# A convolution mixer's input product computed by seven products of half blocks for sixteen of its 24 weight blocks

### What is the reference?

```python
def short_conv_mixer(h, w_in, conv_w, conv_b, w_out):
    bg, cg, xv = jnp.split(h @ w_in, 3, axis=-1)
    u = dwconv3(cg * xv, conv_w, conv_b)        # three taps along the tokens
    return (bg * u) @ w_out

x = x + g1 * short_conv_mixer(rmsnorm(x, norm1_g) * (1 + sc1) + sh1, ...)
x = x + g2 * (square(relu(h2 @ mlp_w1)) @ mlp_w2)
# the second layer: latent attention, then an MLP of the same form
```

### Which lines change?

Blocks 8 to 23 of the input product are taken in pairs, eight units. With A the two weight blocks as 2x2 quarters and B the activations as 2x2 (feature tiles even and odd, tokens in halves), each unit computes the 2x2 result in seven products of 128x512 instead of eight. GpSimd makes four sums of weight quarters for each unit in the two raw buffers themselves and the low parts of the seven weight operands; ScalarE makes their high parts and copies three products out of PSUM; VectorE adds them back. The activations' four sums `t1` to `t4` are made once: GpSimd adds high and low parts of `h` to whole rows (`whole_rows`), VectorE subtracts them and makes the low parts. These forms lie partly in the buffer of `x`, so `x` is loaded from HBM a second time after the last unit, and the output product's first two units take their weights from the same ring of ten slots. The order of the modulation rows and of the loads changes with it.

```diff
+IN_ORDER = ("p1", "p5", "p6", "p3", "p7", "p2", "p4")
+IN_FULL = 6
+IN_COPY, IN_ADD = {"p1": 1, "p5": 2, "p6": 3}, {"p3": 1, "p7": 2}
+T_FORMS = ("t1", "t3", "t4", "t2")
+C_RING, C_FIRST = 10, 4
+C_RUNS = [(u, PRODUCT[p][0], C_FIRST + 14 * u + 2 * i) for u in range(IN_UNITS) for i, p in enumerate(IN_ORDER)]
+for _j in range(RING_OUTS):
+    C_RUNS += [(IN_UNITS + _j, q, C_FIRST + 14 * IN_UNITS + 4 * _j + q) for q in (0, 2)]
+C_OF = {(u, key): i for i, (u, key, _) in enumerate(C_RUNS)}
+C_SLOTS = 14 * IN_UNITS + 4 * RING_OUTS
...
+        raw_pair = new("w0_raw", [P, 2, WSLOT])
+        w_raw = [[raw_pair[:, s, :] for s in range(RINGS[0][1])]]
...
+        t_x = at("t_x", [P, 2, 2, 4, HALF], G0 + KT * N * 4, F32R)
...
-            load(FIRST_INS)
-            load(FIRST_INS + 1)
-            for s in range(2, BLOCKS_IN):
-                load_mod(FIRST_MODS + s)
-                if FIRST_INS + s < BLOCKS_IN + ahead:
-                    load(FIRST_INS + s)
+            for b in range(FIRST_INS, START + 4):
+                load(b)
+            mods_in = iter(range(FIRST_MODS + 2, FIRST_MODS + BLOCKS_IN))
+            for u, n in ((2, 4), (3, 2), (4, 2), (5, 4), (6, 2), (7, 2)):
+                for _ in range(n):
+                    load_mod(next(mods_in))
+                load(START + 2 * u)
+                load(START + 2 * u + 1)
+            for _ in range(4):
+                load_mod(next(mods_in))
+            load(B_OUT)
+            load(B_OUT + 1)
+            load_mod(next(mods_in))
+            load(B_OUT + 2)
+            load(B_OUT + 3)
+            full(sp, ("in", BLOCKS_IN - 1))
+            for j in range(KT):
+                sp.dma_start(x[:, j, :], T["x_t"][:, j, :]).then_inc(x_loaded[j], 16)
+            load_mod(next(mods_in))
             for j in range(KT):
...
+            def whole_rows(pair, odd):
+
+                j = 2 * pair + odd
+                if pair >= 2:
+                    pool.wait_ge(cond_or_low_ready, T_LOW0 + pair - 1)
+                else:
+                    pool.wait_ge(h_lo_done, j + 1)
+                    pool.wait_ge(row_or_form_summed, FIRST_SUMS.index(("scale", 4 + 2 * pair)) + 1)
+                pool.tensor_tensor(t_rows[pair % 2][:, 2 * odd:2 * odd + 2, :].rearrange("p s n -> p (s n)"), h[:, 0, j, :].bitcast(F32),
+                                   h[:, 1, j, :].bitcast(F32), ALU.add).then_inc(ones_or_whole_set, 1)
+
+            def conv_lo(i):
+                pool.wait_ge(c_hi, i + 1)
+                to, raw = c_run(i, 1)
+                pool.tensor_tensor(to, raw, c_run(i, 0)[0].bitcast(F32), ALU.subtract).then_inc(c_lo, 1)
+
+            def conv_unit(u):
+
+                a11, a12, a21, a22 = (raw_quarter(q) for q in range(4))
+                first, made = C_OF[u, "a11"], 4 * u
+                for r in range(2):
+                    _, loaded, k = raw_of(START + 2 * u + r)
+                    pool.wait_ge(loaded, k)
+                if u:
+                    pool.wait_ge(c_lo, first)
+                else:
+                    full(pool, ("in", FIRST_INS + 2))
+                pool.tensor_tensor(sum_pair[:, :, :], a21, a22, ALU.add).then_inc(c_sum, 1)
+                pool.wait_ge(c_sum, made + 1)
+                pool.tensor_tensor(a21, a11, a21, ALU.subtract).then_inc(c_sum, 1)
+                conv_lo(first)
+                pool.wait_ge(c_lo, first + 1)
+                pool.wait_ge(c_sum, made + 2)
+                pool.tensor_tensor(a11, sum_pair[:, :, :], a11, ALU.subtract).then_inc(c_sum, 1)
+                conv_lo(first + 1)
+                pool.wait_ge(c_lo, first + 2)
+                pool.wait_ge(c_sum, made + 3)
+                pool.tensor_tensor(sum_pair[:, :, :], a12, a11, ALU.subtract).then_inc(c_sum, 1)
+                for i in range(2, 7):
+                    conv_lo(first + i)
+
+            for pair in range(2):
+                for odd in range(2):
+                    whole_rows(pair, odd)
+            pool.wait_ge(h_lo_done, KT)
+            split_lo(pool, FIRST_INS)
+            split_lo(pool, FIRST_INS + 1)
+            split_lo(pool, FIRST_INS + 2)
+            whole_rows(2, 0)
+            whole_rows(2, 1)
+            split_lo(pool, FIRST_INS + 3)
+            whole_rows(3, 0)
+            whole_rows(3, 1)
+            for u in range(IN_UNITS):
+                conv_unit(u)
+            for i in range(C_OF[IN_UNITS, 0], len(C_RUNS)):
+                conv_lo(i)
+            for b in range(B_OUT + RING_OUTS, B_MLP0):
                 split_lo(pool, b)
 
...
+            def conv_high(i):
+
+                u, key, pos = C_RUNS[i]
+                before = pos + 1 - C_RING
+                if before < C_FIRST:
+                    full(act, ("in", FIRST_INS + (1, 2, 3)[(pos >= 8) + (pos >= 10)]))
+                else:
+                    act.wait_ge(c_used, before + 1 - C_FIRST)
+                if u >= IN_UNITS:
+                    _, loaded, k = raw_of(B_OUT + u - IN_UNITS)
+                    act.wait_ge(loaded, k)
+                elif key in C_SUMS:
+                    act.wait_ge(c_sum, 4 * u + C_SUMS.index(key) + 1)
+                else:
+                    for r in range(2):
+                        _, loaded, k = raw_of(START + 2 * u + r)
+                        act.wait_ge(loaded, k)
+                to, raw = c_run(i, 0)
+                act.activation(to, raw, ACT.Copy).then_inc(c_hi, 1)
+
+            def copy_product(u, p):
+
+                x_bank, _, z_bank, _ = in_banks(u)
+                act.wait_ge(in_full, IN_FULL * u + IN_ORDER.index(p) + 1)
+                if u:
+                    if p == "p1":
+                        full(act, ("in", START + 2 * u - 2))
+                    else:
+                        act.wait_ge(bias_or_sum_set, ADDED0 + 2 * u - (p == "p6"))
+                to, bank = {"p1": (p1_copy, x_bank), "p5": (p5_copy, z_bank), "p6": (u2_copy, x_bank)}[p]
+                act.activation(to[:, :], bank, ACT.Copy).then_inc(cond_or_copy_act, 1)
...
+            next_run = 5
+            for u in range(IN_UNITS):
+                if u and START + 2 * u - 2 < 3 * KT:
+                    for f in range(3, KT):
+                        if (START + 2 * u - 2 <= 3 * f < START + 2 * u):
+                            keep_factor(f)
+                for p in IN_ORDER:
+                    if p in IN_COPY:
+                        copy_product(u, p)
+                    if next_run < len(C_RUNS):
+                        conv_high(next_run)
+                        next_run += 1
             for j in range(KT):
-                if j < KT - 1:
-                    act.wait_ge(h_free, j + 1)
-                else:
-                    split_hi(BLOCKS_IN - 1 + ahead)
-                    full(act, ("in", BLOCKS_IN - 1))
+                act.wait_ge(in_full, IN_FULL * (IN_UNITS - 1) + IN_ORDER.index("p2" if j % 2 else "p6") + 1)
                 freed(act, ("in", 3 * j + 2))
                 act.activation(h[:, 0, j, :], v32[:, j, :], ACT.Copy).then_inc(h_hi_done, 1)
+            full(act, ("in", BLOCKS_IN - 1))
+            split_hi(B_OUT + RING_OUTS)
             whole, late = late_before(1)
...
-            for s in range(FIRST_INS, BLOCKS_IN):
-                wide_unit(("in", s), s, free=h_free if s == BLOCKS_IN - 1 else None)
+            for s in range(FIRST_INS, START):
+                wide_unit(("in", s), s)
+
+            def in_product(u, p):
+
+                even, odd = ("in", START + 2 * u), ("in", START + 2 * u + 1)
+                x_bank, y_bank, z_bank, _ = in_banks(u)
+                weight, f = PRODUCT[p]
+                out = {"p2": y_bank, "p5": z_bank, "p3": z_bank}.get(p, x_bank)
+                run = C_OF[u, weight]
+                pe.wait_ge(c_lo, run + 1)
+                if p == "p1":
+                    fill(odd)
+                elif p == "p5":
+                    fill(even)
+                elif p == "p4":
+                    pe.wait_ge(bias_or_sum_set, ADDED0 + 2 * u + IN_ADD["p7"])
+                elif p in ("p6", "p3", "p7"):
+                    pe.wait_ge(cond_or_copy_act, COPIED0 + 3 * u + IN_COPY[{"p6": "p1", "p3": "p5", "p7": "p6"}[p]])
+                for pair in range(KT // 2):
+                    if u == 0 and f in T_FORMS:
+                        pe.wait_ge(cond_or_low_ready, T_LOW0 + {(2, "t3"): 5, (2, "t4"): 5, (3, "t3"): 6, (3, "t4"): 7}.get((pair, f), pair + 1))
+                    w, at_w = c_slot(run, pair // 2), pair % 2 * P
+                    for n, (a, b) in enumerate(TERMS):
+                        ins = pe.matmul(out, w[:, a, at_w:at_w + P], in_form(f, b, pair), start=p in ("p1", "p2", "p5") and pair + n == 0,
+                                        stop=pair == KT // 2 - 1 and n == 2, skip_group_check=True)
+                        if behind[0]:
+                            ins.then_inc(c_used, 1)
+                            behind[0] -= 1
+                behind[0] = 2
+                if p == "p4":
```

(154 more changed lines are left out.)

152 lines of the change are left out of this document (96 added, 56 removed).

### What did one profiled run look like?

How to read it: one execution, slowest core, us unless ns; L and a number is a source line. 1 busy time by engine, 2 the same in 40 slices (tenths; PEclk the granted TensorE clock), 3 DMA queues, 4 the chain that set the end, 5 groups by cost and what they waited for, 6 DMA issues and landing times.

```text
span 1433.5 us, 19283 instructions; the slowest of 8 cores (1428.5 to 1433.5 us)
## 1 busy us (share of the span) xinstructions
PE 1408.5 (98%) x7412; PEld 1214.3 (85%) x7412; DVE 831.9 (58%) x1201; ACT 521.6 (36%) x967; POOL 512.4 (36%) x483
## 2 busy tenths in 40 slices
PE   6999999999999999999999999999999999999999
PEld 5888888888888888888888888888778899999999
DVE  5974343377587566556565565655486877663221
ACT  4421111132354342433434343433346676652110
POOL 0042222212228456474746456473214831100000
PEclk9999999999999999999999999999999999999999
DMA  9533222224212322233222313323113100039871
GB/s 287 191 132 107 99 88 89 103 82 138 74 59 103 103 74 80 97 104 103 74 92 79 124 45 103 103 88 118 57 46 91 51 9 1 1 140 327 296 258 56
DMA packets 45436, 153.14 MB, mean 107 GB/s; under 512 B 5529, under 2 KB 8091, under 8 KB 45345
## 3 DMA queue, kind: packets, MB, share of 16 engines
q1 hardware_dynamic: 45346, 151.91, 31.7%
HBM read 151.14 MB, written 0.75 MB: 106 GB/s over the span
## 4 chain that ended last, share of the span: by engine, by line
PE 90%; DVE 3%; issue 2%; POOL 2%; ACT 1%; DMA 1%; SPq 0%; POOLq 0%; DVEq 0%; ACTq 0%
PE ps L1367 49%; PE ps L1566 19%; PE ps L1390 10%; PE ps L1680 2%; PE ps L1750 2%; PE ps L1769 2%; PE ps L1578 2%; DMA x<-in_x_t_dram 1%; PE ps L1703 1%; PE ps L1729 1%; DVE h L1906 1%; PE ps L1474 0%; POOL w_hl L639 0%; POOL k_tok L831 0%; DVE norm_tmp L1897 0%
## 5 line engine op out<-in xcount | busy, mean ns | idle before, releaser
L1367 PE MATMUL ps<-h,w_hl 128*128 128x512 f32 x1584 | 364.8, 390 | 4.0 <-DVE h L1906 3.3
L1367 PEld LDWEIGHTS ps<-h,w_hl 128*128 128x128 f32 x1584 | 295.8, 188 | 69.4 <-DVE h L1906 6.6
L1367 PE MATMUL ps<-h,m_ring 128*128 128x512 f32 x1536 | 350.7, 390 | 0.3 <-DVE h L1906 0.3
L1367 PEld LDWEIGHTS ps<-h,m_ring 128*128 128x128 f32 x1536 | 287.7, 188 | 61.2 <-DVE h L1906 1.8
L801 POOL TENSOR_TENSOR m_ring<-w_raw,m_ring 128x256 fp32r<-128x256 f32 (+1 forms) x192 | 189.8, 996 | 300.9 <-ACT m_ring L1039 300.9
L639 POOL TENSOR_TENSOR w_hl<-w_raw,w_hl 128x1024 fp32r<-128x1024 f32 (+3 forms) x46 | 104.6, 2279 | 360.6 <-ACT w_hl L919 360.2
L2114 DVE SCALAR_TENSOR_TENSOR x<-ps,mod,x 128x512 f32<-128x512 f32 x196 | 147.2, 751 | 134.1 <-PE ps L1566 134.1
L1856 DVE CUSTOM_DVE_ANT_0 mod_raw<-mod_raw,cond_row 128x1024 f32<-128x1024 f32 x80 | 142.3, 1795 | 70.0 <-ACT tmp L1005 62.3
L1566 PE MATMUL ps<-hid_b,m_ring 128*128 128x512 f32 x672 | 162.5, 389 | 0.0
L1566 PEld LDWEIGHTS ps<-hid_b,m_ring 128*128 128x128 f32 x672 | 126.2, 188 | 26.1
L1039 ACT ACTIVATE m_ring<-w_raw 128x256 fp32r<-128x256 f32 (+1 forms) x192 | 91.2, 482 | 148.6 <-PE ps L1566 79.9
(11 more groups left out here) (209 smaller groups left out, 1629.3 us busy)
## 6 DMA issues: line engine op xcount, KB each, us to landing
w_raw<-in_wall_dram SPq DMA_DIRECT2D x164, 512.0 KB, 4.7
mod_raw<-in_mod_rows_dram SPq DMA_DIRECT2D x80, 512.0 KB, 4.4
x<-in_x_t_dram SPq DMA_DIRECT2D x8, 512.0 KB, 10.0
scale_rows<-in_mod_rows_dram SPq DMA_DIRECT2D x8, 512.0 KB, 19.2
shift_rows<-in_mod_rows_dram SPq DMA_DIRECT2D x8, 512.0 KB, 18.9
wo_raw<-in_wall_dram SPq DMA_DIRECT2D x8, 512.0 KB, 8.4
w_raw<-in_wall_dram SPq DMA_DIRECT2D x8, 256.0 KB, 2.7
w_raw<-in_wall_dram SPq DMA_DIRECT2D x4, 384.0 KB, 4.0
```

What stands on the lines that cost most here:

```text
L1367: ins = pe.matmul(out[:, half(z)], w[:, a, cols], src[:, b, k, half(z)], start=first and n == 0, stop=last and n == 2)
```

### What were the times without the change?

| | before |
|---|---|
| median of 3 runs | 1434.42 us (1432.98 to 1435.73) |
| the profiled execution's own time | 1435.5 us |
| its span on the slowest core (core 4) | 1433.5 us |
| spans of the eight cores | 1428.5 to 1433.5 us |
| TensorE matmuls, busy | 7412, 1408.5 us (98%) |
| VectorE busy | 831.9 us (58%) |
| ScalarE busy | 521.6 us (36%) |
| GpSimd busy | 512.4 us (36%) |
| DMA | 153.14 MB, mean 107 GB/s |

### What was predicted before the run?

TensorE bounded the stage, with GpSimd's operations and the reload becoming the nearer limit. 14 us saved in the units, less 9 for the wait behind them and 1 in the first unit, gave 4 us saved: 1430 us, between 1421 and 1442.

### Did it help?

Change in run time: +2.2%.

| | before | after |
|---|---|---|
| median | 1434.41 us (1432.98 to 1435.73, 4 runs) | 1466.05 us (1461.32 to 1467.7, 4 runs) |
| ratio | | 1.0215, 95% interval 1.019 to 1.0241 |
| span of the slowest core | 1433.5 us (core 4) | 1464.3 us (core 7) |
| spans of the eight cores | 1428.5 to 1433.5 | 1452.7 to 1464.3 |
| matmuls, TensorE busy | 7412, 1408.5 us | 7316, 1400.0 us |

The account below looks back on a forecast made before the run.

Parts of the forecast that it names:

- 14 us saved in the units: Eight units replacing sixteen blocks: 160 us instead of 174.1 us, which saves 14 us.
- 1 us in the first unit: First unit: its activation forms fit into VectorE's idle time but for about 1 us.
- GpSimd's eleven operations and the reload set the pace of a unit: Units: four sums and seven low parts on GpSimd must finish before both raw buffers reload; cycle about 20.7 us.
- The size of that cycle, 20.7 us from 1.35 us for an operation: Units: eleven GpSimd operations 14.9 us, load of two blocks 5.3 us, handoffs half a microsecond.
- strongest way to the other side: Units: VectorE holds GpSimd's operations nearer 1.6 us, cycle 23.4, units 177, kernel 1447 us; slower by over 0.2%: 0.3.
- 160 us for the eight units: Eight units: 36.2 us for start and end plus six cycles of 20.7 us.
- 7.6 was forecast: First unit, prepared ahead: its raw buffers are free about 7.6 us after it starts.
- 28.6: End of the units: about 9.5 us until the last unit starts, then its own 19.05 us.
- A wait of 9 us ahead of the output product, behind the last filter: After the units: filter, addition and low part precede the next stage's first matmul; TensorE waits about 9 us.
- its 11.6: End of the units: next stage's first matmul comes about 11.6 us after the second to last product.
- The first four blocks at no cost: Blocks 0 to 3: the prediction names no cost there and has no term for them.
- The second load of x costs little: Under the next stage: the rows of x are loaded again, said to cost little; no size given.

### Why was the prediction wrong?

The forecast was 1430 us, 4 us less than before: 14 us saved in the units, 9 us lost in a wait behind them, 1 us in the first unit. The kernel took 1466.05 us.

The main cause is that GpSimd and VectorE slow each other, in a cycle that GpSimd must finish before the raw weights can be loaded again. In the eight units GpSimd's operations took 1.62 us on average, and units followed every 23.9 us on the slowest core (22.9 on the median one) where their matmuls need 19.05. With VectorE's filters and modulation sums left out of the units, GpSimd's operations took 1.29 us, the loads followed every 20.2 us, and the units took 164.8 us instead of 182.5 (medians of the cores), which is less than the 174.1 us of the sixteen blocks that they replace. With the reloads of seven units left out instead, the operations stayed slow (1.66 us) and TensorE's waits for GpSimd fell from 12.7 us to 0.8 or less. So it is the slow operations and the reload together that are too long for a unit. On the slowest core the units account for 14.5 of the 30.8 us lost, the first four blocks for 5.4, by the same slowing, and the wait behind the units with the slow matmuls after it for 12.4.

- **That GpSimd's eleven operations and the reload set the pace of a unit:** right. The chain of waits runs through them, and TensorE waited 17.9 us for the low parts on the slowest core (median of the cores 12.7).
- **The size of that cycle, 20.7 us from 1.35 us for an operation:** this step failed. The forecast took the median of a stage in which VectorE was busy for 14 to 25 of every 40 us and added a little. In the units VectorE was busy for 26 of every 40 us (122.8 of 188.7) and GpSimd for 28, and the operation took 1.62 us, close to the 1.6 us that the forecast named as its strongest way to the other side. Even that case ended at 1447 us, 19 us short. The reload took what was estimated (4.6 to 7.7 us for two blocks against 5.3). The cycle of 20.2 us with VectorE's filters and sums left out, at 1.29 us for an operation, shows that the rest of the cycle was sized rightly.
- **160 us for the eight units:** 188.6 us on the slowest core. Of the 28 us more, the six cycles make 19 (143.2 us against 124.2). The stretch up to the first reload took 13.4 us where 7.6 was forecast, and no core took less than 12.6 us with VectorE's filters and sums left out, so this term was mis-sized by itself. The stretch from the last reload to the end took 32.0 us against 28.6. Inside these terms lie waits that the forecast did not have: 5.2 us for five copies by ScalarE, 2.5 us for the activation forms of the first unit where 1 us was allowed, and two units at a granted clock of 0.87 behind a wait, 3 us each (22.62 us for one of them, less 19.05 of matmuls and 0.55 of waits).
- **A wait of 9 us ahead of the output product, behind the last filter:** right, 9.7 us on the slowest core, though the pieces that the forecast named add up to 10.8 us and not to its 11.6; measured, the stretch from the second to last product to the next stage took 12.2 us. Not foreseen: the 66 matmuls behind it took 17.6 us instead of 15.0. With the seven low parts made ahead of the filter, the wait was 2.5 us and the kernel 1459.24 us.
- **The first four blocks at no cost:** this step failed too; the forecast had no term for them. GpSimd's four additions of whole rows made two VectorE operations beside each pair of them take 3.4 to 3.5 us instead of 1.2 to 1.3, all on the way to the next row of `h`, and blocks 0 to 3 took 48.0 us instead of 42.6. With these additions moved to VectorE they took 43.0 us.
- **The second load of x costs little:** right; behind the start of the output product the kernel lost 2.7 us, all of it in those 66 slow matmuls.

The Trainium skill, "SBUF — State Buffer", section "Who interferes with whom", says that a VectorE instruction with two SBUF inputs contends with a GpSimd instruction that reads SBUF, and that one with at most one such input, outside the two-port modes, does not. The trace of the changed kernel agrees, VectorE by form, 129 to 302 us:

```profile
L2125 DVE CUSTOM_DVE_ANT_0 mod_raw<-mod_raw,cond_row 128x1024 f32<-128x1024 f32 x19 | 35.4, 1880 | 11.6 <-DMA mod_raw<-in_mod_rows_dram 11.6
L2293 DVE SCALAR_TENSOR_TENSOR conv_tmp<-z_ring,vec,conv_tmp 128x1024 f32<-128x1024 f32 x10 | 15.5, 1552 | 0.4
...
L2302 DVE TENSOR_TENSOR v<-ps,conv_tmp 128x1024 f32<-128x1024 f32 x5 | 6.1, 1225 | 0.2
L2280 DVE TENSOR_TENSOR z_ring<-ps,conv_tmp 128x1024 f32<-128x1024 f32 x5 | 6.1, 1224 | 19.0 <-ACT conv_tmp L1173 18.8
```

The modulation sums and filter taps, with two inputs in SBUF, take 1.88 and 1.55 us where 1.22 and 1.29 are what they take alone; the products with one input from PSUM keep their 1.22 us, as did one at 183.76 us that ran beside a GpSimd operation (183.33 to 184.87 us).

Left open: how much the reload costs apart from the contention. With it left out, VectorE's additions came late instead (one wait of 6.8 us in the first unit), and only two cores ran the units at full clock: 169.7 and 169.8 us, 4 us less than the blocks of before. No run shows whether the units can beat those blocks with both the reloads and all of VectorE's work kept.

### What carries over to other kernels?

Saving matmuls pays only if the engines that feed them have room in the same stretch: add up GpSimd's operations and the reload that must wait for them, at the duration that the operation has beside a busy VectorE, and compare that cycle with the matmuls' time. Before work is put on an idle GpSimd, look at which VectorE operations run beside it: those with two inputs in SBUF are stretched, and if they are on the path to the first matmuls, the "free" engine is not free. When the last pieces of a stage come out together, put the short work that the next stage needs first ahead of the long filter.

### What did the runs show of the hardware?

- A VectorE operation of 128x1024 with two inputs in SBUF went from 1.22 to 3.41 us beside a GpSimd operation of the same size, which itself takes about 2.4 us: nearly the sum of the two. GpSimd's 128x512 operation went from 1.29 to about 2.2 us in the same way.
- After a wait of 7.8 us, 12 matmuls of 128x512 took 5.49 us, against 2.88 at full pace: the lower of the two clock levels (1.2 against 2.4 GHz). The Trainium skill, "TensorE: Matmul & The Clock Gate", section "What's actually happening", has the engine at 1.2 GHz when idle; the rows agree. In a later unit they took 5.49 us too, behind a wait of 2.9 us; behind one of 3.0 us in the first blocks they took 3.02. So a wait can cost about 2.6 us more than its length, and does not always. Timeline of TensorE, changed kernel:

```profile
183.31 5.49 PE L1764 MATMUL ps<-h,c_ring 128*128 128x512 f32 x12 [7.78 <-POOL c_ring L902]
...
251.23 5.49 PE L1764 MATMUL ps<-h,c_ring 128*128 128x512 f32 x12 [2.92 <-POOL c_ring L902]
```

- Whole cores ran at a granted clock of 0.81 for 100 us and more in the runs with the raw weights kept, 0.262 us for a matmul instead of 0.227, with TensorE busy all the time. On one of the two chips the kernel before kept cores at full clock in each execution, and the kernel with the raw weights kept never did; the runs do not say why.
